# The softmax weights of each attention unit transposed by a DMA, and their product with V moved to another gap

**Profiler page.** How to read it: one execution, slowest core, us unless ns; L and a number is a source line. 1 busy time by engine, 2 the same in 40 slices (tenths; PEclk the granted TensorE clock), 3 DMA queues, 4 the chain that set the end, 5 groups by cost and what they waited for, 6 DMA issues and landing times.

```text
span 1841.1 us, 29484 instructions; the slowest of 8 cores (1836.3 to 1841.1 us)
## 1 busy us (share of the span) xinstructions
PE 1798.6 (98%) x10384; PEld 944.0 (51%) x10384; DVE 716.6 (39%) x1854; ACT 449.2 (24%) x1124; POOL 164.3 (9%) x191
## 2 busy tenths in 40 slices
PE   6999999999999999999999999999999999999997
PEld 2466654554555545555444444456665555544443
DVE  0000376766666764443212121222222222146666
ACT  0111254555555542111111111111111111003321
POOL 3000000000000000000000000000000000004432
PEclk9999999999999999999999999999999999999999
DMA  9940625302202203322345444536443444576832
GB/s 147 171 71 1 96 41 100 47 11 38 47 1 47 47 1 47 49 35 37 55 77 85 80 69 69 84 65 108 70 67 68 69 70 69 83 192 188 233 129 114
DMA packets 41420, 141.76 MB, mean 77 GB/s; under 512 B 5888, under 2 KB 9472, under 8 KB 38272
## 3 DMA queue, kind: packets, MB, share of 16 engines
q0 software_dynamic: 27440, 97.36, 33.2%
q1 hardware_dynamic: 13840, 42.51, 8.2%
HBM read 218.72 MB, written 22.42 MB: 131 GB/s over the span
## 4 chain that ended last, share of the span: by engine, by line
PE 88%; DMA 3%; DVE 3%; issue 3%; ACT 2%; DVEq 0%; POOL 0%; ACTq 0%; SPq 0%; POOLq 0%
PE ps L449 26%; PE ps L438 20%; PE ps L344 14%; PE ps L457 13%; PE ps L477 11%; DMA QA<-x 2%; PE ps L354 2%; ACT SCR L508 2%; DMA RING<-w 1%; DVE SCR L651 1%; PE ps L398 1%; PE ps L411 1%; PE ps L316 1%; PE ps L371 1%; DVE SCR L696 0%
## 5 line engine op out<-in xcount | busy, mean ns | idle before, releaser
L438 PE MATMUL ps<-XT,RING 128*128 128x512 bf16 (+2 forms) x2560 | 494.2, 347 | 0.0
L449 PE MATMUL ps<-XT,RING 128*128 128x512 bf16 (+2 forms) x2560 | 483.7, 347 | 0.0
L449 PEld LDWEIGHTS ps<-XT,RING 128*128 128x128 bf16 x2560 | 250.5, 98 | 220.1
L438 PEld LDWEIGHTS ps<-XT,RING 128*128 128x128 bf16 x2560 | 241.8, 98 | 208.9 <-issue 11.9
L716 DVE SCALAR_TENSOR_TENSOR SCR<-SCR,ps 128x512 f32<-128x512 f32 (+2 forms) x80 | 48.6, 607 | 481.5 <-PE ps L457 481.5
L775 POOL DMA_DIRECT2D RING<-w x140 | 74.5, 539 | 1267.4 <-PE ps L438 544.4
L508 ACT ACTIVATE SCR<-SCR,nm 128x257 f32<-128x257 f32 (+1 forms) x272 | 133.5, 493 | 169.2 <-DVE nm L636 158.6
L344 PE MATMUL ps<-XT,RING 128*128 128x512 bf16 (+2 forms) x768 | 147.3, 354 | 19.6 <-DMA RING<-w 13.9
L566 ACT ACTIVATE SCR<-ps 128x512 f32<-128x512 f32 (+2 forms) x80 | 42.6, 533 | 426.2 <-PE ps L449 426.2
L457 PE MATMUL ps<-QA,RING 128*128 128x512 bf16 (+2 forms) x640 | 130.7, 347 | 0.0
L457 PE MATMUL ps<-YC,RING 128*128 128x512 bf16 (+2 forms) x640 | 130.7, 347 | 0.0
(11 more groups left out here) (123 smaller groups left out, 1372.0 us busy)
## 6 DMA issues: line engine op xcount, KB each, us to landing
RING<-w POOLq DMA_DIRECT2D x140, 512.0 KB, 6.8
y<-RING SPq DMA_DIRECT2D x16, 1024.0 KB, 5.1
XT<-x SPq DMA_DIRECT2D x17, 512.0 KB, 5.4
YC<-x SPq DMA_DIRECT2D x17, 256.0 KB, 9.6
QA<-x SPq DMA_DIRECT2D x17, 256.0 KB, 9.3
XT<-xt POOLq DMA_DIRECT2D x8, 512.0 KB, 23.5
YC<-w POOLq DMA_DIRECT2D x8, 512.0 KB, 43.0
XT<-wo POOLq DMA_DIRECT2D x2, 2048.0 KB, 28.5
```

The source lines that it names most:

```text
L438: ins = e.matmul(bank(b)[:, 0:w], lhsT=slot(i)[:, kc, :], rhs=xcut(n)[:, kc, :], start=kc == 0, stop=kc == 15)
L449: ins = e.matmul(bank(b)[:, 0:w], lhsT=slot(i)[:, kc, :], rhs=xcut(n)[:, kc, :], start=kc == 0, stop=kc == 15)
```

**Starting point.**

| | before |
|---|---|
| time, median of 3 runs | 1842.96 us (1841.98 to 1842.97) |
| time of the profiled execution | 1842.67 us |
| its span, slowest core (all: 1836.3 to 1841.1) | 1841.1 us |
| TensorE busy | 1798.6 us, 98% of the span |
| VectorE busy | 716.6 us, 39% |
| ScalarE busy | 449.2 us, 24% |
| the eight transposes of the units, first to last start | 215.9 to 702.9 us |
| TensorE, VectorE, ScalarE busy from 500 to 600 us | 98.3%, 67.4%, 50.4% |
| granted TensorE clock, all cores | 0.997 to 0.998 |

**Task.**

```python
def hybrid_layer(x, conv_prev, attend_fn, w_in, conv_w, w_conv_out, w_attn_out, w_out, ln_g, ln_b):
    proj = jnp.einsum('bld,de->ble', x, w_in)
    gb, gc, h, z_c, q, k, v, z_a, gate_c, gate_a = jnp.split(proj, SPLIT_OFFSETS, axis=-1)
    conv_out, conv_state = short_conv(gc * h, conv_prev, conv_w)
    y_c = jax.nn.silu(z_c) * gb * conv_out
    o, k_state, v_state = attend_fn(q, k, v)          # the window attention below
    y_a = jax.nn.silu(z_a) * o
    merged = (jax.nn.sigmoid(gate_c) * jnp.einsum('blc,cd->bld', y_c, w_conv_out)
              + jax.nn.sigmoid(gate_a) * jnp.einsum('bla,ad->bld', y_a, w_attn_out))
    out = jnp.einsum('bld,de->ble', merged, w_out)
    return layer_norm(ALPHA * x + out, ln_g, ln_b), k_state, v_state, conv_state

def sink_window_attend(q, k, v, delta, valid, sinks):   # window of 128 keys, 4 query heads per kv head
    s = jnp.einsum('...qkgd,...skd->...kgqs', q, k) * (HEAD_DIM ** -0.5)
    s = jnp.where(valid, s - alibi_slopes()[:, :, None, None] * delta, NEG)
    m = jnp.maximum(jnp.max(s, axis=-1, keepdims=True), sink)
    p = jnp.exp(s - m)
    denom = jnp.sum(p, axis=-1, keepdims=True) + jnp.exp(sink - m)
    return jnp.einsum('...kgqs,...skd->...qkgd', p / denom, v)
```

**Patch.** The transposes on TensorE, their PSUM bank and ScalarE's copy are gone; SyncE issues one DMA with transposition per unit, Pn (128 x 1024, bf16) to PTs (128 x 8 x 128), after the unit's normalisation and after P times V of two units before. The next unit's normalisation waits for that DMA. P times V of unit k - 2 stands alone in the odd gap, halfway between the scores of two units. The two cache copies stand on SyncE's queue after the ninth transposition. The identity matrix is no longer loaded, and Pn is zeroed once. The hunks that only rename a semaphore or drop the identity are left out.

```diff
@@ -62,11 +62,10 @@
                     w += [("ce", c, n)]
                 k = g // 2
                 if g % 2 == 0:
-                    w += [("n", unit(k - 1))] if unit(k - 1) else []
+                    w += [("n", unit(k - 1)), ("pt", unit(k - 1))] if unit(k - 1) else []
                     w += [("s", unit(k))] if unit(k) else []
-                    w += [("pv", unit(k - 3))] if unit(k - 3) else []
                 else:
-                    w += [("pt", unit(k - 1))] if unit(k - 1) else []
+                    w += [("pv", unit(k - 2))] if unit(k - 2) else []
                 g += 1
     assert (g // 2) - 3 >= nu
     w += [("z", b, n) for b in range(8) for n in range(NCUT)]
@@ -171,7 +168,7 @@
         vT = KV[:, 2 * NTOK:].rearrange("p (t e) -> p t e", t=17)
         tbuf = [SCR[:, 0:1040].rearrange("p (i s) -> p i s", i=4), SCR[:, 1040:2080].rearrange("p (i s) -> p i s", i=4)]
         Pn = SCR[:, 2080:2592].bitcast(BF16).rearrange("p (i s) -> p i s", i=4)
-        PTs = [SCR[:, 2592 + 512 * i:3104 + 512 * i].bitcast(BF16).rearrange("p (a b s) -> p a b s", a=2, b=2) for i in range(2)]
+        PTs = [SCR[:, 2592 + 512 * i:3104 + 512 * i].bitcast(BF16).rearrange("p (c s) -> p c s", c=8) for i in range(2)]
         ubuf2 = [SCR[:, 3616 + 514 * i:4130 + 514 * i] for i in range(2)]
         ubuf = [b_[:, 2:514] for b_ in ubuf2]
         gcs = SCR[:, 4644:5156]
@@ -386,23 +383,13 @@
                                     ins = e.matmul(bank(BS[half])[32 * sl:32 * sl + 32, si * 256:si * 256 + 128], lhsT=qsf[hs, j, s0:s0 + 32],
                                                    rhs=kcT[hs, j, 4 * sq + sl, :], start=True, stop=True, tile_position=(64 * half, 32 * sl))
                     ins.then_inc(p_s, 1)
-                elif kind == "pt":
-                    u = it[1]
-                    b = take(BPT, (a_pt, o_))
-                    e.wait_ge(d_id, 48)
-                    e.wait_ge(v_n, 4 * ORD[("n", u)])
-                    for half in range(2):
-                        for blk in range(1 if u[0] == 0 else 0, 2):
-                            for ri in range(2):
-                                c0 = ((half * 2 + blk) * 2 + ri) * 128
-                                ins = e.transpose(bankb(b)[:, c0:c0 + 128], Pn[:, half * 2 + ri, blk * 128:(blk + 1) * 128], identb[:])
-                    ins.then_inc(p_pt, 1)
                 elif kind == "pv":
                     u = it[1]
                     t, j, h_ = u
                     b = take(BPV, (a_pv, o_))
-                    P = PTs[UN[u] % 2]
-                    e.wait_ge(a_pt, ORD[("pt", u)])
+
+                    P = PTs[UN[u] % 2].rearrange("p (a r b) s -> p a b r s", a=2, r=2)
+                    e.wait_ge(d_pt, 16 * ORD[("pt", u)])
                     e.wait_ge(a_v, ORD[("v", t)])
                     if t < 16:
                         for blk in range(1 if t == 0 else 0, 2):
@@ -507,15 +494,6 @@
                         e.wait_ge(v_t, 4 * (o_ - 1) + i + 1)
                         e.activation(out=tbuf[k][:, i, lo:257], in_=tbuf[k][:, i, lo:257], func=AF.Exp, scale=-1.0, bias=nm[:, k, i:i + 1],
                                      accum_out=den[:, k, i:i + 1]).then_inc(a_e, 1)
-                elif kind == "pt":
-                    u = it[1]
-                    P = PTs[UN[u] % 2]
-                    e.wait_ge(p_pt, o_)
-                    if o_ > 2:
-                        e.wait_ge(p_pv, o_ - 2)
-                    src = bankb(BPT).rearrange("p (a b s) -> p a b s", a=2, b=2)
-                    b0 = 1 if u[0] == 0 else 0
-                    e.activation(out=P[:, :, b0:2, :], in_=src[:, :, b0:2, :], func=AF.Copy, bias=0.0, scale=1.0).then_inc(a_pt, 1)
                 elif kind == "pv":
                     u = it[1]
                     t, j, h_ = u
@@ -621,8 +599,9 @@
                         e.wait_ge(d_const, 16 * 5)
                         e.tensor_scalar(out=nsnk[:], in0=nsnk[:], scalar1=-1.0, scalar2=None, op0=ALU.mult).then_inc(v_neg, 1)
                         e.tensor_scalar(out=nsnks[:], in0=nsnks[:], scalar1=-1.0, scalar2=None, op0=ALU.mult).then_inc(v_neg, 1)
-                        e.wait_ge(v_neg, 2)
-                        e.wait_ge(d_id, 48)
+                        e.memset(Pn, 0.0).then_inc(v_neg, 1)
+                        e.wait_ge(v_neg, 3)
+                        e.wait_ge(d_tab, 32)
                     if o_ > 2:
                         e.wait_ge(v_n, 4 * (o_ - 2))
                     sk = nsnk[:, (2 * j + h_) * 4:(2 * j + h_) * 4 + 4] if t < 16 else nsnks[:, 4 * j:4 * j + 4]
@@ -646,7 +625,7 @@
                     e.reciprocal(out=rden[:, k, :], in_=den[:, k, :]).then_inc(v_rd, 1)
                     e.wait_ge(v_rd, o_)
                     if o_ > 1:
-                        e.wait_ge(p_pt, o_ - 1)
+                        e.wait_ge(d_pt, 16 * (o_ - 1))
                     for i in range(4):
                         e.tensor_scalar(out=Pn[:, i, lo:256], in0=tbuf[k][:, i, lo:256], scalar1=rden[:, k, i:i + 1], scalar2=None,
                                         op0=ALU.mult).then_inc(v_n, 1)
@@ -834,9 +812,20 @@
             e.wait_ge(v_vo, 2)
             for i in range(2):
                 e.dma_start(out=vo_d[i], in_=vout[:, i, :]).then_inc(d_vo, 16)
-            e.wait_ge(a_pv, 8)
+
+            def transpose(u):
+                o_ = ORD[("pt", u)]
+                e.wait_ge(v_n, 4 * ORD[("n", u)])
+                if o_ > 2:
+                    e.wait_ge(p_pv, o_ - 2)
+                e.dma_start_transpose(out=PTs[UN[u] % 2], in_=Pn.rearrange("p i s -> p (i s)")).then_inc(d_pt, 16)
+
+            for u in UNITS[:9]:
+                transpose(u)
             e.dma_start(out=ks_d[:, :, :], in_=ck_d[:, DS:WIN, :]).then_inc(d_keep, 16)
             e.dma_start(out=vs_d[:, :, :], in_=cv_d[:, DS:WIN, :]).then_inc(d_keep, 16)
+            for u in UNITS[9:]:
+                transpose(u)
             e.wait_ge(a_cs, 8)
             e.dma_start(out=cst_d.rearrange("p (c r) -> p c r", c=8), in_=csall[:]).then_inc(d_cst, 16)
```

More of the change, by code:

```diff
@@ L117, in build_nc @@
     b_d = din("lnb", [128, D])
-    id_d = din("ident", [128, 128])
     dp_d = din("dprompt", [128, 256])
@@ L144, in build_nc @@
         RING = sb("RING", [128, NRING, 2048], BF16)
-        identb = sb("identb", [128, 128], BF16)
         negd = sb("negd", [128, 256], BF16)
@@ L225, in slot @@
             return RING[:, i % NRING, :].rearrange("p (k j) -> p k j", k=16)
-        d_qs = sem("d_qs"); d_const = sem("d_const"); d_id = sem("d_id")
+        d_qs = sem("d_qs"); d_const = sem("d_const"); d_tab = sem("d_tab")
         d_xq = [[sem("d_xq%d_%d" % (n, q)) for q in range(4)] for n in range(2)]
@@ L240, in build_nc @@
         p_e = sem("p_e")
-        p_s = sem("p_s"); p_pt = sem("p_pt"); p_pv = sem("p_pv")
+        p_s = sem("p_s"); d_pt = sem("d_pt"); p_pv = sem("p_pv")
         a_k = sem("a_k"); a_v = sem("a_v"); a_q = sem("a_q"); v_q = sem("v_q"); v_ko = sem("v_ko"); v_vo = sem("v_vo")
         v_neg = sem("v_neg"); v_qs = sem("v_qs")
-        v_sk = sem("v_sk"); v_t = sem("v_t"); a_e = sem("a_e"); v_rd = sem("v_rd"); v_n = sem("v_n"); a_pt = sem("a_pt"); a_pv = sem("a_pv")
+        v_sk = sem("v_sk"); v_t = sem("v_t"); a_e = sem("a_e"); v_rd = sem("v_rd"); v_n = sem("v_n"); a_pv = sem("a_pv")
         a_cg = sem("a_cg"); v_cc = sem("v_cc"); v_cu = sem("v_cu"); a_cz = sem("a_cz"); v_t1 = sem("v_t1"); v_s1 = sem("v_s1"); v_s2 = sem("v_s2")
@@ L283, in build_nc @@
                 r_ += 4
-        BS, BPT, BPV = (4, 5), 6, 7
+        BS, BPV = (4, 5), 7
         def unit_lo(u):
@@ L424, in prog_pe @@
                                     c0 = si * 128 + sl * 32
-                                    ins = e.matmul(bank(b)[hs, c0:c0 + 32], lhsT=vc[:, 4 * (2 * h_ + si) + sl, g * 64:(g + 1) * 64], rhs=P[:, half, 0, c0:c0 + 32],
+                                    ins = e.matmul(bank(b)[hs, c0:c0 + 32], lhsT=vc[:, 4 * (2 * h_ + si) + sl, g * 64:(g + 1) * 64], rhs=P[:, half, 0, si, 32 * sl:32 * sl + 32],
                                                    start=False, stop=si == 1 and sl == 3, tile_position=(0, half * 64))
@@ L799, in prog_pool @@
                 e.dma_start(out=XT[:, 16 * o:16 * (o + w)], in_=xt_d[:, 16 * o:16 * (o + w)]).then_inc(d_x[n], 16)
-            e.dma_start(out=identb[:], in_=id_d[:, :]).then_inc(d_id, 16)
-            e.dma_start(out=negd[:], in_=dp_d[:, :]).then_inc(d_id, 16)
-            e.dma_start(out=tabs, in_=ds_d.rearrange("p (a s) -> p a s", a=4)).then_inc(d_id, 16)
+            e.dma_start(out=negd[:], in_=dp_d[:, :]).then_inc(d_tab, 16)
+            e.dma_start(out=tabs, in_=ds_d.rearrange("p (a s) -> p a s", a=4)).then_inc(d_tab, 16)
             for i in range(4, 8):
@@ L952 @@
     shared = {"w": np.stack(ws), "wo": np.ascontiguousarray(wos), "cw": cw, "snk": snk, "snks": np.ascontiguousarray(snks),
-              "lng": lng, "lnb": lnb, "ident": np.eye(128, dtype=f32), **_host_tables()}
```

(1 more changed line is left out.)

**Forecast.** From 215.9 to 702.9 us TensorE, 98% busy at full clock, was taken to bound the kernel. Sum: 1843 - 27 (transposes) + 10 (cache copies) + 4 (narrow-cut stalls) = 1830 us, range 1810 to 1935.

**After the run.** The kernel now needs 5.2% more time.

| | before | after |
|---|---|---|
| time, median | 1842.96 us | 1938.44 us (1933.91 to 1941.12, 4 runs) |
| ratio to before, 95% interval | | 1.0517 (1.0492 to 1.0542) |
| time of the profiled execution, its span | 1842.67, 1841.1 us | 1941.12, 1939.3 us |
| spans of the eight cores | 1836.3 to 1841.1 us | 1900.9 to 1939.3 us |
| granted TensorE clock, all cores | 0.997 to 0.998 | 0.969 to 0.979 |

The kernel became 95.5 us slower, 5.2%. The two traces agree with that: the spans differ by 98.2 us. All times here leave out runs in which the cores of one die showed a much lower clock than those of the other.

What follows compares the result with a forecast made beforehand.

Steps and rivals of the forecast that it cites:

- faster as the likeliest: Chances given for the whole kernel's time: 0.50 faster, 0.08 the same, 0.42 slower.
- The eight transposes go, the gain is 0.40 us per unit, 27 us: In TensorE's gaps between dense groups: 0.45 us of transposes per unit goes, 0.05 returns; about 0.40 x 68 = 27 us gained.
- The extra gap for P times V: On TensorE: P times V no longer shares a gap with the scores, one more switch per unit, estimated 0.05 us.
- A transpose lands after some 4 us, and one buffer then stalls only the narrow cuts, some 4 us in all: VectorE's next normalisation waits until the DMA has read the one P buffer; landing near 4 us, stalls some 4 us in all.
- one landing time for all 68 units: One round is the landing plus about 1.5 us, to fit a mean of 6.8 us per unit; landing below some 5.3 us.
- The store of 136 KB that landed after 9.3 us: Row of the kernel before, used to price the landing: a plain DMA with 136-byte pieces from the same queue takes 9.3 us.
- The 256 KB store beside it in the forecast, 2.0 us: Row of the kernel before, used to price the landing: a plain 256 KB DMA from the same queue lands in 2.0 us.
- The tenth transpose stands behind the two cache copies, about 10 us once: On SyncE's queue: copies land after 25.6 us, P times V has about 15 us in hand, TensorE loses about 10 us once.
- The forecast's strongest way to slower: If a transpose lands in 7 us: a round 8.5 us, the stage 578 us instead of 487, the time about 1935 us.

**Why the prediction was wrong.**

The forecast was 1830 us, within 1810 to 1935, with faster as the likeliest; the kernel took 1938.4 us instead of 1843.0. The main cause: a transposing DMA that is in flight together with weight loads or cache copies lands after 10 to 24 us instead of 3, and TensorE stands until it has landed. Nine such waits cost 108 us in the trace, and the lower clock after them about 16. With 24 of the weight loads left out the kernel took 1858.4 us; with the cache copies and the gate loads also moved behind the last transpose, 1831.8.

- "The eight transposes go, the gain is 0.40 us per unit, 27 us": right in kind. A pair of dense groups with its gaps shrank from 8.12 to 7.78 us, 0.34 per unit, 23 us. The extra gap for P times V, put at 0.05 us, took 0.45 - 0.34 = 0.11.
- "A transpose lands after some 4 us, and one buffer then stalls only the narrow cuts, some 4 us in all": right for a transpose with the engines to itself. The median landing is 3.1 us, and the narrow cuts cost up to 1.5 us each, 8.3 in all, at the scores. The mistake is in the next point.
- The step that failed is the use of one landing time for all 68 units. The sum put the weight loads nowhere, though the stretch held them: GpSimd reloads four weight buffers of 512 KB in every channel block, just when the narrow cuts free them. The transpose that was issued at 548.35 us, just after two of these loads and before two more, took 18.4 us. For the first 4.7 us only packets of the loads ran; then its 1056 packets of about 250 bytes, which are through within 1.8 us when alone, took some 14 us. The number of packets is the larger part of what a transpose loses against a plain copy: with plain copies of the same 256 KB in rows of 2 KB the kernel took 1876.1 us, in pieces of 256 bytes 1918.7, with the transposes 1938.4. The Trainium skill, "DMA: Bandwidth & Descriptors", section "Queues, rings and completion order", states that each DMA engine goes round the queues that have work and drains one packet, typically of several descriptors, before it goes to the next. These three times agree with it in direction only: no run shows how many of the profile's packets make one such packet, and the 4.7 us without any packet of the transpose do not look like turns taken from its issue on.
- A row of before already held the sign, and was read otherwise. The store of 136 KB that landed after 9.3 us was put down to pieces of 136 bytes. It has 144 packets of about 1 KB, and what it met was loads: it was issued at 767.14 us, after four weight loads between 761.8 and 766.9. The queues from 767 to 772 us have packets of the loads alone, and those from 772 to 776 nearly all of the store's:

```profile
767.14 0.35 SPq L841 DMA_DIRECT2D cst<-csall  x1
...
q0 software_dynamic: 206, 0.72, 98.9%
...
q0 software_dynamic: 156, 0.57, 88.3%
q1 hardware_dynamic: 142, 0.14, 12.4%
```

- The 256 KB store beside it in the forecast, 2.0 us, had the engines to itself (no other queue has a packet from 185 to 188 us). So the two rows were the prices of a quiet and of a busy moment, and 4 us between them was the price of neither.
- "The tenth transpose stands behind the two cache copies, about 10 us once": right. The wait was 13.2 us in the trace, and with the copies moved behind all transposes the kernel took 1926.3 us, 12 less. The terms were less good than their difference: the transpose landed after 22.8 us instead of 25.6, and P times V had 9.9 us in hand instead of 15.
- The forecast's strongest way to slower, every transpose landing after 7 us, gave 1935 us, within 4 us of the outcome, by another road: 3 us for most transposes, and 10 to 24 for about one per channel block. The number was near by luck; the mechanism was another. It sat at the upper bound of the range, which therefore missed by 3 us.
- The lower clock was not in the sum. After a wait of 14 us the granted clock was 0.68 on average over the next 7 us, and the next dense group took 5.54 us instead of 3.63.
- The other half of the change did no harm: with P times V moved and the transposes left on TensorE the kernel took 1842.2 us.

What stays open is how much the transposing itself adds to the number of packets: the difference of 20 us between the transposes and the pieces of 256 bytes is no larger than the spread of the latter's four runs. That it adds something is seen at the weight loads, which landed after 12.4 us beside the transposes and after 7.2 beside the pieces. Why the first packet waits 3 to 5 us beside loads, with few packets as with many, wasn't isolated, and neither was why the nine waits differ so much, from 5.4 to 16.7 us.

**What to carry to other kernels.**

A landing time read in a quiet stretch holds only there: before a DMA is put on the path of the engine that sets the end, list what else is in flight when each of its instances is issued, above all loads that are released by the same event. Do the same for the rows from which its price is read. Count its packets and not only its bytes, since beside other loads the small packets stretched it most here. And a wait of TensorE is paid again in the clock, the short ones too: nine waits of 5 to 17 us cost 16 us of it with the transposes, eight of 3.7 to 12.5 us cost 14.5 with plain copies.

**What the runs showed of the hardware.**

- A transposing DMA of 128 x 1024 bf16 between SBUF buffers landed after a median of 3.1 us, a plain copy of the same bytes after 2.3 us. The Trainium skill, "Advanced Engine Details and Errata", section "X-Bar Transpose (TRN2)", states that transposing DMAs are as fast as regular ones; alone on the engines that is nearly so here, beside weight loads it is not: 18.4 us for one such transpose from 548 us on, where the plain copy in 2 KB rows landed after at most 8.0 us beside such loads from 495 to 520 us.
- A DMA that SyncE issued just after weight loads had no packet for the first 4.7 us as a transpose (548.35 us), 3.2 us as a copy in 2 KB rows (506.65 us), and some 5 us as a store to memory in the kernel before (767.14 us); with the engines to itself a transpose (505.13 us) had all its packets between 1.1 and 2.9 us after its issue.
- The transposes also disturb the loads: these landed after 12.4 us (median of the four from 540 to 570 us) beside transposes, after 7.8 us beside the plain 2 KB copies from 495 to 520 us, after 7.2 us beside pieces of 256 bytes, and after 7.4 us in the kernel before.
